# Down projection of the first feed-forward: four outputs together and four one by one, or all eight one by one

## What was changed

All eight outputs are made one by one, each over all 22 hidden tiles. Only the first of them waits for the hidden tiles. The weights are laid out in that order, 22 units as before. ScalarE rounds hidden tiles 6 to 13 ahead of the fifth weight unit and 14 to 21 ahead of the sixth; before, they were rounded four at a time ahead of the fifth, sixth, seventh and eighth. The number of matmuls, the bytes loaded, the banks of the outputs and VectorE's program stay the same.

```diff
--- before.py
+++ after.py
@@ -1000,7 +1000,7 @@
             own["tile_done"].skip(6)
             next_at = {14: (0, 1), 15: (2, 3), 17: (4,), 20: (5,), 23: (6,), 24: (7,)}
             for j in range(4, 25):
-                for k in range(4 * j - 10, min(4 * j - 6, FT)):
+                for k in range(*{4: (6, 14), 5: (14, FT)}.get(j, (0,))):
                     down_hi(k)
                 split_hi(At(U0["ff_out"] + j))
                 for k in next_at.get(j, ()):
@@ -2791,22 +2791,13 @@
             wait_bank(At(t_ret + 94))
             wait_bank(At(t_ret + 95))
             d0 = U0["ff_out"]
-            for k in range(FT):
-                own["tile_split"].next()
-                if k % 2 == 0:
-                    wh, wl = weights(At(d0 + k // 2))
-                for n in range(4):
-                    at_ = k % 2 * 4 + n
-                    m = three(ffn_bank(n), wt(wh, at_), wt(wl, at_), h_high(k), h_low[:, k, :], k == 0, k == FT - 1)
-                    if at_ == KT - 1:
-                        m.then_inc(unit_used, 1)
-                    elif k == FT - 1:
-                        m.then_inc(S["tile_done"], 1)
-            for n in range(4, KT):
+            for n in range(KT):
                 for k in range(FT):
-                    at_ = (n - 4) * FT + k
+                    at_ = n * FT + k
+                    if n == 0:
+                        own["tile_split"].next()
                     if at_ % KT == 0 or k == 0:
-                        wh, wl = weights(At(d0 + FT // 2 + at_ // KT))
+                        wh, wl = weights(At(d0 + at_ // KT))
                     m = three(ffn_bank(n), wt(wh, at_ % KT), wt(wl, at_ % KT), h_high(k), h_low[:, k, :], k == 0, k == FT - 1)
                     if at_ % KT == KT - 1:
                         m.then_inc(unit_used, 1)
@@ -3381,12 +3372,9 @@
     return np.concatenate([f, np.zeros((2, 1, P, UNIT), np.float32)], 1).reshape(-1, P, UNIT)
 
 
-def by_depth(w):
-
-    f = w.reshape(FT, P, 2, 4, P).transpose(2, 0, 1, 3, 4)
-    first = f[0].reshape(FT // 2, 2, P, 4, P).transpose(0, 2, 1, 3, 4).reshape(FT // 2, P, UNIT)
-    last = f[1].transpose(2, 0, 1, 3).reshape(FT // 2, KT, P, P).transpose(0, 2, 1, 3).reshape(FT // 2, P, UNIT)
-    return np.concatenate([first, last])
+def by_output(w):
+
+    return w.reshape(FT, P, KT, P).transpose(2, 0, 1, 3).reshape(FT, KT, P, P).transpose(0, 2, 1, 3).reshape(FT, P, UNIT)
 
 
 def gdn_units(w):
@@ -3442,7 +3430,7 @@
         "merge": feature_units(b_ret),
         "out": feature_units(i["w_out"][0]),
         "ff_in": interleave(feature_units(ff[:, :D_FF]), feature_units(ff[:, D_FF:])),
-        "ff_out": by_depth(i["w_ffn_out"][0]),
+        "ff_out": by_output(i["w_ffn_out"][0]),
         "gdn_in": gdn_units(i["w_in_2"][0]),
         "mix_out": feature_units(i["w_out_2"][0]),
         "kv": np.concatenate([feature_units(i["xa_w_kv_2"][0][:, :D]), token_units(i["xa_w_kv_2"][0][:, D:])]),
```

## What the kernel has to compute

```python
D_FF = -(-8 * D_MODEL // (3 * 256)) * 256          # 2816 = 22 tiles of 128
...
        hffn = modulate(rmsnorm(x, g_norm2[l]), shift2, scale2)
        a, u = jnp.split(jnp.einsum('bsd,df->bsf', hffn, w_ffn_in[l]), 2, axis=-1)
        x = x + gate2[:, None, :] * jnp.einsum('bsf,fd->bsd', jax.nn.silu(a) * u, w_ffn_out[l])
```

## The kernel as it stood

| | before |
|---|---|
| median of 3 runs | 2055.19 us (2054.67 to 2055.41) |
| the profiled execution | 2054.5 us |
| its span, first to last instruction | 2052.7 us |
| busy PE / DVE / ACT / POOL | 98% / 51% / 46% / 45% |
| mean granted TensorE clock | 0.997 of full speed |
| chain that ended last, share of PE | 78% |

### Its profile

The page is one execution under the profiler, slowest core; times in us unless marked ns, Lnnn a source line. Parts: engine busy times, 40 slices in busy tenths (PEclk is TensorE's granted clock), DMA queues, the critical chain, the costliest instruction groups (busy, mean ns, idle before and its releaser), DMA issues.

```text
span 2052.7 us, 31073 instructions
## 1 busy us (share of the span) xinstructions
PE 2011.9 (98%) x11334; PEld 1672.8 (81%) x11334; DVE 1043.9 (51%) x1370; ACT 944.0 (46%) x1191; POOL 920.4 (45%) x430
## 2 busy tenths in 40 slices
PE   9999999999999999999999999988999999999999
PEld 5888878787878788899998887767898778888887
DVE  4354433354545454776664537876661266555312
ACT  4476662323233243555553247678663335444321
POOL 3232234242424244366654447768365134444453
PEclk9999999999999999999999999999999999999999
DMA  8112113333342422233333222210234023332331
GB/s 334 62 62 62 62 63 128 137 111 136 99 152 92 158 92 92 73 103 102 111 104 102 93 87 67 73 62 3 102 125 134 31 82 103 98 96 92 102 103 62
DMA packets 56105, 202.87 MB, mean 99 GB/s; under 512 B 6224, under 2 KB 8400, under 8 KB 54608
## 3 DMA queue, kind: packets, MB, share of 16 engines
q1 hardware_dynamic: 56016, 201.65, 29.7%
HBM read 199.53 MB, written 2.10 MB: 98 GB/s over the span
## 4 chain that ended last, share of the span: by engine, by line
PE 78%; issue 8%; DVE 6%; POOL 4%; ACT 4%; DMA 0%; POOLq 0%; DVEq 0%; SPq 0%; ACTq 0%
PE acc L2365 13%; PE acc L2367 13%; PE acc L2366 13%; PE aux L2365 6%; PE aux L2367 6%; PE aux L2366 6%; PE aux L2763 3%; PE aux L2765 3%; PE aux L2764 3%; POOL w_lo L577 3%; PE acc L2669 2%; PE aux L2567 1%; DVE qkvf L2023 1%; POOL cfy L615 1%; PE aux L2562 1%
## 5 line engine op out<-in xcount | busy, mean ns | idle before, releaser
L577 POOL TENSOR_TENSOR w_lo<-raw,w_hi 128x1024 fp32r<-128x1024 f32 x315 | 771.9, 2455 | 1076.2 <-ACT w_hi L649 1075.3
L649 ACT ACTIVATE w_hi<-raw 128x1024 fp32r<-128x1024 f32 x315 | 332.9, 1060 | 570.0 <-PE acc L2367 326.6
L2365 PE MATMUL acc<-x_hi,w_hi 128*128 128x512 f32 (+1 forms) x1016 | 399.7, 393 | 8.2 <-DVEq L1356 4.0
L2367 PE MATMUL acc<-x_hi,w_lo 128*128 128x512 f32 (+1 forms) x1016 | 393.5, 387 | 0.0
L2366 PE MATMUL acc<-x_lo,w_hi 128*128 128x512 f32 (+1 forms) x1016 | 393.2, 387 | 0.0
L2365 PEld LDWEIGHTS acc<-x_hi,w_hi 128*128 128x128 f32 x1016 | 191.4, 188 | 52.4 <-DVEq L1356 6.0
L2367 PEld LDWEIGHTS acc<-x_hi,w_lo 128*128 128x128 f32 x1016 | 191.2, 188 | 39.2
L2366 PEld LDWEIGHTS acc<-x_lo,w_hi 128*128 128x128 f32 x1016 | 191.4, 188 | 37.4 <-issue 0.5
L1398 DVE SCALAR_TENSOR_TENSOR adac<-ada,c_act,adac 128x1024 f32<-128x1024 f32 x28 | 38.8, 1385 | 95.3 <-DMA ada<-in_ada 94.8
L615 POOL TENSOR_TENSOR cfy<-cfy,tn 128x512 f32<-128x512 f32 x51 | 69.6, 1364 | 21.5 <-ACT tn L649 18.7
L2365 PE MATMUL aux<-x_hi,w_hi 128*128 128x512 f32 x192 | 75.1, 391 | 1.4 <-POOL w_lo L577 1.4
(11 more groups left out here) (627 smaller groups left out, 4555.1 us busy)
## 6 DMA issues: line engine op xcount, KB each, us to landing
raw<-in_weights SPq DMA_DIRECT2D x322, 512.0 KB, 3.5
ada<-in_ada SPq DMA_DIRECT2D x32, 512.0 KB, 3.8
ada<-in_ada_first SPq DMA_DIRECT2D x8, 1024.0 KB, 12.3
resid<-in_x SPq DMA_DIRECT2D x2, 1024.0 KB, 6.3
out<-resid SPq DMA_DIRECT2D x16, 128.0 KB, 1.8
decay<-in_tables SPq DMA_DIRECT2D x4, 256.0 KB, 4.8
memf<-in_mem SPq DMA_DIRECT2D x1, 1024.0 KB, 5.1
angles<-in_tables SPq DMA_DIRECT2D x1, 512.0 KB, 6.2
```

Source lines behind the costliest of these rows:

```text
L577: nc.gpsimd.tensor_tensor(lo_home(u), raw[s][:], hi_home(u).bitcast(F32), ALU.subtract).then_inc(lo_ready, 1)
L649: return nc.scalar.activation(out, in_, func, **kw)
L2365: M(out, a_hi, b_hi, start=first, stop=False)
L2367: return M(out, a_lo, b_hi, start=False, stop=last)
```

## On the chip

The kernel needs nearly the same time, 0.39% more.

| | before | after |
|---|---|---|
| median | 2055.37 us (7 runs, 2054.67 to 2055.94) | 2062.58 us (7 runs, 2061.49 to 2066.34) |
| span of the profiled execution | 2052.7 us | 2060.8 us |
| mean granted TensorE clock | 0.997 | 0.997 |
| projection, its first matmul to the successor's | 123.20 us | 130.27 us |
| output 0 (after) or 22 steps of 0.70 us (before) | 15.40 us | 24.51 us |

The ratio of the mean times is 1.0039, with a 95% interval of 1.0029 to 1.005. The medians differ by 7.2 us (1.0035) and the means by 8.1 us, since three of the seven runs after the change took 2063.4 to 2066.3 us. The kernel is clearly slower either way. In the profiled executions the projection alone took 7.07 us more (130.27 - 123.20).

What follows compares the result with a forecast made beforehand. TensorE was taken to bound the projection before; after, output 0 waits for VectorE's low parts. 2055.2 + 9.2 us of TensorE's loss = 2064.4 us, range 2061.3 to 2066.8 us.

Steps and rivals of the forecast that it cites:

- The main cause: Projection, output 0: TensorE wants a hidden tile every 0.70 us, all 22 by 1086.5 us; VectorE can't deliver them.
- VectorE's timetable: Projection's start: tile 2 ready at 1074.1 us, tiles 6 to 21 from 1079.13 us, tile 21 ready at about 1094.9 us.
- The loss of output 0: Projection, output 0: it ends at 1095.8 us and not at 1086.5 us, so TensorE loses 9.2 us.
- The 1.0 us for the restart and the last step: End of output 0: about 1.0 us on top of tile 21 being ready at about 1094.9 us.
- The two stretched low parts: VectorE's tiles 6 to 21: GpSimd's splits of weight units five and six fall inside this stretch, 4.1 us more.
- the way out that the forecast named: Low parts meet GpSimd's splits less or not at all: 5 us of loss or less, about 2059 us; within 0.2% 6%.
- nothing gives this back: Projection after output 0: TensorE is full and the next phase hangs on output 7 as before; the 9.2 us loss stays.
- Nothing to gain: Outputs 0 to 2 end earlier, which gains nothing: ScalarE takes them up behind unit 15 of the ring's order, as before.

## Afterwards

### Why the prediction was right

- **The main cause, stated outright.** TensorE makes output 0 alone and wants a new hidden tile every 0.70 us. VectorE can't deliver the low parts of the tiles at that rate from where it stands, so output 0 took 24.51 us and not 15.40 us. With output 0 taking no low parts, and all else as in the changed kernel, the time was 2054.72 us, as before; with two outputs sharing each tile it was 2055.20 us. So the one-by-one order and the weight layout cost nothing by themselves, and ScalarE's new order, put into the kernel before alone, cost nothing either (2055.47 us, against 2055.53 us of the kernel before beside it).
- **VectorE's timetable came out as computed.** The forecast put tile 21's low part at 1094.9 us and the end of output 0 at 1095.8 us; the trace has 1095.06 and 1095.91 us, with the projection starting 0.26 us later than assumed. The loss of output 0 was forecast as 9.2 us (by its own two ends, 1095.8 and 1086.5 us, it is 9.3), and the trace has 9.1 us (24.51 - 15.40). The 1.0 us for the restart and the last step, which no row of before gave, came out as 0.85 us. The loss is made of VectorE's late start (the low part of tile 2 starts 2.2 us after TensorE's first matmul, where TensorE wants it after 1.4 us), its 0.73 us for a tile against 0.70, and three low parts of 2.8 us each in place of 0.7: that of tile 3, which is stretched in the kernel before too, and those of tiles 13 and 20.
- **The two stretched low parts were 4.1 us of the sum.** With GpSimd's splits of the fifth and sixth weight units held back until VectorE had made all low parts, the time fell to 2058.73 us and the projection by 4.07 us. So the collision is real, and each of the two splits cost the end 2.0 us. This also settles the way out that the forecast named, low parts that meet no split: it gave about 2059 us for it. The Trainium skill (SBUF — State Buffer, section "SBUF: two separate sides") states that VectorE, with two inputs in SBUF, and a GpSimd instruction that reads SBUF exclude each other from a shared port pair for a whole instruction. By that rule a low part that comes behind the start of a split waits for its end; the trace agrees, since one low part beside each of the splits that start at 1083.74 and 1090.93 us lasts 2.75 to 2.79 us and the others 0.70 us. The splits pay too, by less: these two took 2.91 and 2.85 us, where the split at 1098.69 us, with no low part beside it, took 2.40 us.
- **The step that failed: "nothing gives this back".** Something did. In the kernel before, the projection's matmuls came every 0.2333 us; in the changed kernel, those of outputs 1 to 7, behind the waits, came every 0.2289 us. Over 462 matmuls that is 2.0 us back, so the projection lost 7.07 us and not 9.1, and the time rose by 7.2 us and not 9.2. The forecast of 2064.4 us was 1.8 us above the median of 2062.58 us, and this term is of that size; against the mean of 2063.5 us it was 0.9 us too high. The forecast had read the spacing as a constant of the work, but it changed without a change of operands or shapes. What changes it stays open.
- **The half clock was hidden in this profile.** The forecast had no term for it, and that it needed none was luck. After TensorE had been busy for 2.54 us of 5.77 us, the granted clock was 0.54 over 3.75 us, and matmuls came 0.43 us apart. The nine matmuls of this stretch took 3.75 us in place of 2.1, so TensorE fell behind by 1.6 us. But it had caught up with VectorE again by tile 13, for which it waited 1.28 us, so the end of output 0 still hung on VectorE. With the two splits held back, the same two waits (1.43 and 1.80 us) were again followed by a lower clock (0.62 over 4.19 us); with two outputs for each tile and one wait of 1.1 us it stayed at 1.00. The Trainium skill (TensorE: Matmul & The Clock Gate, section "What's actually happening") says that the array is throttled by default and that activity releases it, with 1.2 and 2.4 GHz as the two levels; the trace agrees, with matmuls 0.43 us apart in this stretch and 0.23 us around it.
- **Nothing to gain was rightly seen.** Outputs 0 to 2 end earlier, but ScalarE takes them up at the same place of its order as before: it rounded output 0 for the next projection at 1142.46 us (1133.97 us before), though the output was done at about 1096 us. The next phase starts behind output 7 in both kernels.
- **Still open.** The span of the profiled execution grew by 8.1 us, 7.07 of them in the projection; 0.3 us lie ahead of it and 0.8 us behind the next phase's first matmul (859.1 against 858.4 us), and neither was traced to a cause. The medians differ by less, 7.2 us. The seven runs of the changed kernel spread over 4.9 us and those of before over 1.3 us; a half clock that falls differently from run to run could do this, but that is a guess: there is no profile of one of the longer runs.

### What to carry to other kernels

When a loop order is changed so that one output is made ahead of the others, compare the rate at which TensorE then wants its operands with the rate of the engine that makes them, and take that engine's rate with its collisions in it. Here two outputs for each hidden tile (1.4 us) covered VectorE's 0.73 us and its stretched operations but for one wait of 1.1 us, and one output (0.70 us) didn't. An engine that is busy for less than half of a phase can still be the limit at its start: VectorE was busy for 56.55 of the projection's 123.20 us in the kernel before, and had no work at all from 1099.09 to 1130.92 us.

### What the runs showed that was not expected

- The spacing of the same 512-column matmuls, at a granted clock of 1.00, has more than one steady value. Over the 462 matmuls behind the first 66 of the projection it was 0.2333 us before and 0.2289 us after; the three other kernels with a wait of TensorE in the projection had 0.2289 us too, and the one without a wait took the 123.20 us of before. In all six traces the shorter spacing stands only where TensorE had waited in the projection. But a wait isn't enough: in the kernel after, behind two waits and the half clock, the 20 spacings from 1080.92 to 1085.59 us were still 0.2335 us on average. What brings the shorter spacing about wasn't isolated. The next phase isn't touched: most of its matmuls of 512 columns came every 0.2268 us in all six traces.
- The first spacing right behind a wait was 0.34 us (1074.40 to 1074.74) and not 0.23. With the 0.17 us by which a matmul is shown longer than its spacing, the wait shown as 1.43 us cost 1.71 us: 1.83 us from the matmul ahead (1072.57 to 1074.40) and 0.34 us behind, in place of 0.23 us each.
- One wait in the projection was free. With outputs 0 and 1 together TensorE waited 1.1 us, and the projection was still 0.54 us shorter than before (122.66 against 123.20 us).
